# Own buffers and early x loads for the last four output tiles, and a store that accumulates onto the bias

### What is the reference?

```python
y = jnp.einsum('bte,ed->btd', jnp.concatenate([o_a, o_h], axis=-1), w_out) + b_out
r = (DEEPNORM_ALPHA * x + y).astype(jnp.float32)
mu = jnp.mean(r, axis=-1, keepdims=True)
var = jnp.mean(jnp.square(r - mu), axis=-1, keepdims=True)
r = (r - mu) * lax.rsqrt(var + LN_EPS) * ln_gain + ln_bias
return r.astype(x.dtype)          # x: (2, 8192, 1024) float32
```

### What does the change do?

Tiles 12 to 15 get four buffers of their own, in space where the projection's input `XT` lay. Their x is loaded in one go, ahead of the store of tile 8. Before the first store, the bias is written to the output rows of tiles 12 to 14. For these three tiles GpSimd leaves out the bias addition and issues itself a DMA that adds the buffer onto the output. Tile 15 keeps its two halves on VectorE.

```diff
+    LNB += [A(f"lnb{4 + i}", [128, DM], F32, at=x_at + 2 * 8192 + 4096 * i) for i in range(4)]
+    def lnb(k):
+        return LNB[k % 4 if k < 12 else k - 8]
...
 # resid(k), stats(k), rnorm(k) and GpSimd's product use lnb(k)
-                e.wait_ge(S[f"xn{k % 4}"], 16 * (k // 4 + 1))
+                e.wait_ge(S[f"xn{k % 4 if k < 12 else k - 8}"], 16 * (k // 4 + 1) if k < 12 else 16)
...
 # GpSimd
                     e.wait_ge(S["gga"], k + 1)
-                    e.tensor_tensor(out=b[:, :], in0=b[:, :], in1=LNP[:, DM:2 * DM], op=ALU.add).then_inc(S["gbi"], 1)
+                    if k < 12:
+                        e.tensor_tensor(out=b[:, :], in0=b[:, :], in1=LNP[:, DM:2 * DM], op=ALU.add).then_inc(S["gbi"], 1)
+                    else:
+                        if k == 12:
+                            e.wait_ge(S["bof"], 16 * 3)
+                        t = (k % 4) * 128
+                        e.dma_start(out=d_out[t:t + 128, :], in_=b[:, :], accum_op=ALU.add).then_inc(S[f"so{k - 8}"], 16)
...
 # SyncE
-            for k in range(15):
+            e.wait_ge(S["lnp"], 16)
+            for k in range(12, 15):
+                e.dma_start(out=d_out[(k % 4) * 128:(k % 4) * 128 + 128, :], in_=LNP[:, DM:2 * DM]).then_inc(S["bof"], 16)
+            for k in range(12):
                 t = (3 - k // 4) * 512 + (k % 4) * 128
+                if k == 8:
+                    e.wait_ge(S["pg"], 12)
+                    for i in range(12, 16):
+                        loadn(i)
                 e.wait_ge(S["gbi"], k + 1)
-                e.dma_start(out=d_out[t:t + 128, :], in_=LNB[k % 4][:, :]).then_inc(S[f"so{k % 4}"], 16)
-                if k + 4 < 16:
+                e.dma_start(out=d_out[t:t + 128, :], in_=lnb(k)[:, :]).then_inc(S[f"so{k % 4}"], 16)
+                if k + 4 < 12:
                     e.wait_ge(S[f"so{k % 4}"], 16 * (k // 4 + 1))
                     loadn(k + 4)
```

More of the change, by code:

```diff
@@ L190, in build_nc @@
              "gs gga gbi "
-             "vsc vto vsu vps vke vqe vat vst vvh vo vad vgt2 voh vr vb vag vga vbi").split()
+             "vsc vto vsu vps vke vqe vat vst vvh vo vad vgt2 voh vr vb vag vga vbi bof xn4 xn5 xn6 xn7 so4 so5 so6").split()
     with ExitStack() as es:
@@ L708, in rnorm @@
                 e.wait_ge(S["anm"], k + 1)
-                e.activation(out=LNB[k % 4][:, :], in_=LNB[k % 4][:, :], func=AF.Identity, scale=v[:, 14:15], bias=v[:, 15:16]).then_inc(S["arn"], 1)
+                e.activation(out=lnb(k)[:, :], in_=lnb(k)[:, :], func=AF.Identity, scale=v[:, 14:15], bias=v[:, 15:16]).then_inc(S["arn"], 1)
             for n in range(-2, 20):
@@ L977, in resid @@
             def resid(k):
-                v, b = MV[k % 2], LNB[k % 4]
+                v, b = MV[k % 2], lnb(k)
                 e.wait_ge(S["pY"], k + 1)
-                e.wait_ge(S[f"xn{k % 4}"], 16 * (k // 4 + 1))
+                e.wait_ge(S[f"xn{k % 4 if k < 12 else k - 8}"], 16 * (k // 4 + 1) if k < 12 else 16)
                 if k != 13:
@@ L1056, in _ @@
                 aggregate(k)
-            b = LNB[3]
+            b = lnb(15)
             e.wait_ge(S["arn"], 16)
@@ L1142, in _ @@
                 if 0 <= k < 16:
-                    b = LNB[k % 4]
+                    b = lnb(k)
                     if k == 0:
@@ L1196, in loadn @@
                 t = (3 - k // 4) * 512 + (k % 4) * 128
-                e.dma_start(out=LNB[k % 4][:, :], in_=d_xN[t:t + 128, :]).then_inc(S[f"xn{k % 4}"], 16)
+                e.dma_start(out=lnb(k)[:, :], in_=d_xN[t:t + 128, :]).then_inc(S[f"xn{k % 4 if k < 12 else k - 8}"], 16)
             e.wait_ge(S["pg"], 4)
@@ L1215, in _ @@
                 e.wait_ge(S["vbi"], half + 1)
-                e.dma_start(out=d_out[384:512, c:c + 512], in_=LNB[3][:, c:c + 512]).then_inc(S["so3"], 16)
+                e.dma_start(out=d_out[384:512, c:c + 512], in_=lnb(15)[:, c:c + 512]).then_inc(S["so3"], 16)
             for i in range(4):
-                e.wait_ge(S[f"so{i}"], 16 * (5 if i == 3 else 4))
+                e.wait_ge(S[f"so{i}"], 16 * (5 if i == 3 else 3))
+            for i in range(4, 7):
+                e.wait_ge(S[f"so{i}"], 16)
     return nc
```

### What did one profiled run look like?

One profiled execution on the slowest core, in us unless ns is written; L12 is line 12 of the kernel. 1 busy time (PEld: TensorE's weight loads), 2 busy tenths in 40 slices (PEclk: granted clock), 3 DMA queues, 4 the chain that ended last, 5 costly groups with the idle time before them and its releaser, 6 DMA issues.

```text
span 632.5 us, 11784 instructions; the slowest of 8 cores (628.4 to 632.5 us)
## 1 busy us (share of the span) xinstructions
PE 504.6 (80%) x3488; PEld 241.1 (38%) x3488; DVE 449.4 (71%) x773; ACT 416.3 (66%) x695; POOL 165.3 (26%) x140
## 2 busy tenths in 40 slices
PE   0789599988998767789999997557688998987890
PEld 0335244544444333344444443223334334333330
DVE  1223049898989985678888787457887888887574
ACT  2335468777877536578878885558877887874542
POOL 6000004122122140002111212001113446446476
PEclk9989889999999769999999998769899999998996
DMA  9999957731135591000000003800040221221324
GB/s 135 155 186 183 186 143 117 134 118 60 59 118 69 111 127 21 2 1 2 1 2 2 1 2 89 111 2 2 1 135 1 101 101 68 99 102 68 129 104 166
DMA packets 29806, 50.80 MB, mean 80 GB/s; under 512 B 1456, under 2 KB 23600, under 8 KB 29616
## 3 DMA queue, kind: packets, MB, share of 16 engines
q0 software_dynamic: 19808, 17.83, 21.0%
q1 hardware_dynamic: 9936, 32.22, 15.6%
HBM read 56.86 MB, written 8.39 MB: 103 GB/s over the span
## 4 chain that ended last, share of the span: by engine, by line
PE 35%; ACT 20%; DVE 16%; issue 14%; DMA 9%; POOL 3%; another core or an unknown queue 1%; DVEq 1%; ACTq 1%; POOLq 0%; SPq 0%
PE pr L228 13%; PE ps L228 11%; DMA xt<-xT 5%; PE pv L454 3%; ACT x L627 2%; ACT x L625 2%; DMA stg<-tab 2%; DVE y L870 2%; DVE p L805 2%; ACT sig L629 2%; ACT x L631 2%; ACT px L589 2%; DVE rb L813 2%; ACT lnb L709 2%; PE pv L302 2%
## 5 line engine op out<-in xcount | busy, mean ns | idle before, releaser
L228 PE MATMUL ps<-xt,w 128*128 128x512 bf16 x576 | 149.4, 406 | 0.0
L228 PE MATMUL pr<-xt,w 128*128 128x512 bf16 x384 | 93.5, 390 | 6.4 <-DMA w<-w_in 6.3
L228 PEld LDWEIGHTS ps<-xt,w 128*128 128x128 bf16 x576 | 57.3, 104 | 64.7 <-issue 16.6
L1089 POOL TENSOR_TENSOR rb<-tg,rb 128x512 f32<-128x512 f32 x16 | 28.9, 1808 | 188.8 <-DVE rb L813 188.8
L625 ACT ACTIVATE x<-ps,der 128x512 f32<-128x512 f32 x40 | 27.6, 690 | 69.2 <-PE ps L228 55.1
L1134 POOL TENSOR_TENSOR s<-yr,cm 128x384 bf16<-128x384 f32 x32 | 26.4, 826 | 141.1 <-DVE yr L944 141.1
L228 PE MATMUL pr<-w,xs 128*128 128x512 bf16 x160 | 38.5, 405 | 22.2 <-DMA w<-w_in 17.2
L813 DVE RECIPROCAL rb<-pv 128x256 f32<-128x256 f32 x32 | 55.8, 1746 | 0.0
L228 PEld LDWEIGHTS pr<-xt,w 128*128 128x128 bf16 x384 | 34.8, 99 | 48.5 <-issue 13.1
L1147 POOL TENSOR_TENSOR lnb<-lnb,lnp 128x1024 f32<-128x1024 f32 x15 | 35.3, 2352 | 67.6 <-ACT lnb L709 67.6
L589 ACT ACTIVATE px<-ps 128x928 f32<-128x928 f32 (+1 forms) x48 | 46.6, 971 | 7.6 <-PE ps L278 7.6
(11 more groups left out here) (124 smaller groups left out, 1041.8 us busy)
## 6 DMA issues: line engine op xcount, KB each, us to landing
stg<-tab SPq DMA_DIRECT2D x12, 896.0 KB, 5.8
w<-w_in POOLq DMA_DIRECT2D x8, 1024.0 KB, 15.4
lnb<-xN SPq DMA_DIRECT2D x16, 512.0 KB, 4.1
out<-lnb SPq DMA_DIRECT2D x15, 512.0 KB, 2.7
xt<-xT POOLq DMA_DIRECT2D x4, 1024.0 KB, 29.6
xt<-xT POOLq DMA_DIRECT2D x4, 512.0 KB, 11.9
w<-w_out POOLq DMA_DIRECT2D x2, 1024.0 KB, 13.9
vx<-vx SPq DMA_DIRECT2D x16, 120.0 KB
```

The costliest lines, as they stand in the source:

```text
L228: ins = e.matmul(out, lhsT=lhs(k), rhs=rhs(k), start=(k == 0), stop=(k == 7))
L1089: e.tensor_tensor(out=RB[u % 2][:, :], in0=TG[u % 3][:, :], in1=RB[u % 2][:, :], op=ALU.mult).then_inc(S["gpr"], 1)
```

### How long did it take before?

| what | value |
|---|---|
| median of three runs | 634.49 us |
| profiled execution: its own time / span of its slowest core | 634.09 / 632.5 us |
| spans of the eight cores | 628.4 to 632.5 us |
| busy PE / DVE / ACT / POOL | 80% / 71% / 66% / 26% |
| DMA: hardware queue / software queue | 32.22 MB / 17.83 MB |

### Did it help?

Change in run time: -0.37%.

The changed kernel took 632.68 us (median of seven runs) against 635.03 us for the kernel before, timed in the same round. The ratio is 0.9963 with a 95% interval of 0.995 to 0.9975: 2.35 us faster. Timed again later on beside the experiments it took 632.39 against 633.42 us, ratio 0.9978 (0.9961 to 0.9994). The profiled execution took 632.68 us, its slowest core spans 631.1 us; before it was 634.09 and 632.5 us.

A forecast was written before the change was run, and what follows sets the result against it. The prediction took the last 20 us, where only output tiles run, as what counts. Two gains of 1.8 us sum to 3.6 us, the accumulating store hidden or showing half a microsecond: 631.1 us, range 629.3 to 635.0.

The forecast's parts named there:

- The wait for x of the last tile goes: Last residual on VectorE: with x loaded early it starts some 0.2 us behind TensorE, at about 618.1, removing 1.8 us.
- The gain product takes 0.69 instead of 2.47 us: VectorE's first gain half at the end: GpSimd, without three additions, is through by about 623 us, removing 1.8 us.
- The two gains as separate terms of 1.8 us: Last 20 us: earlier residual and faster gain product, 1.8 us each, sum 3.6 us, all on the path.
- The bias stores and the early loads lie in stretches that have room: Three bias stores written ahead and x loaded early: both lie in stretches that have room, outside the 3.6 us sum.
- The accumulating store is hidden or shows by half a microsecond: GpSimd's last accumulating store, issued at about 622 us with about 6.5 us free: hidden or shows by half a microsecond.
- the forecast end of 628.9: End on VectorE's side after both gains, near 628.9 us, against which the last accumulating store's landing was held.
- An accumulating store of 512 KB at roughly 7 us: Landing of GpSimd's accumulating store: half the 13.9 us median of 1 MB software loads, 7 us, would roughly just fit.
- Slower if three such stores of 8 us queue up: Accumulating stores of about 8 us queue: third lands near 637 instead of 632.5, time about 639 us; slower 0.11.

### Why was the prediction right on the engines and short on the last store?

The main cause of the outcome: behind TensorE's last matmul the engines became 3.5 us shorter on the slowest core (VectorE ended 12.16 us behind TensorE before, 8.62 after), and 2.1 us of that went back, because the last accumulating store kept the DMA engines busy when the final two stores came: from VectorE's last addition to the end of the span it took 2.4 us before and 4.5 after. Over the eight cores the tail, from TensorE's end to the end of the span, shrank from a median of 14.43 to 13.16 us.

- *The wait for x of the last tile goes, worth 1.8 us.* Right on the core that it was read from. There the last residual started 1.93 us behind TensorE's end before; over the eight cores it was 1.1 to 2.0 us, median 1.38. After the change it was 0.17 us on all cores, so the typical worth was 1.2 us.
- *The gain product takes 0.69 instead of 2.47 us, worth 1.8 us.* Right in size. Before, on three cores GpSimd's last addition held up the first gain product, on the five others mainly the bias half behind it (2.64 us); either way VectorE's four last operations lost 1.7 to 2.1 us. VectorE's end was forecast near 626.5 us (628.9 less a landing of some 2.4) and came at 626.63. The Trainium skill, SBUF — State Buffer, section "Who interferes with whom", states that a VectorE instruction with two SBUF inputs contends with a GpSimd instruction that reads SBUF; the trace agrees: 0.69 us with GpSimd idle, 2.47 us beside its addition, while the residual, which reads one operand from PSUM, took 1.22 us beside GpSimd's operations in both kernels.
- *The two gains as separate terms of 1.8 us.* Right as a sum, since the change has both. Neither alone shortened the kernel: with only the own buffers and the early loads the ratio was 1.0015 (0.9999 to 1.0032), as GpSimd's additions held VectorE up by what it had won, and it still ended 11.6 us behind TensorE. With only the bias stores and the accumulating stores it was 1.0005 (0.9994 to 1.0017). There VectorE did end 1.1 us earlier by the median, but 0.9 us of it was lost again behind VectorE's end, and the load of x, in flight together with the first accumulating store, landed in 3.7 to 5.1 us instead of 3.2 to 4.1.
- *The bias stores and the early loads lie in stretches that have room.* No cost shows, but neither was timed by itself. With all three GpSimd stores plain and no bias written ahead the ratio was 0.9952 (0.9935 to 0.9968), with the bias written ahead and only the third store plain it was 0.9952 (0.9934 to 0.997).
- *The accumulating store is hidden or shows by half a microsecond.* This is the step that failed. It showed by 2.1 us. Two things were missed. First, the prediction has GpSimd done with tile 14 at about 623 us and yet issues that tile's store at about 622, before there is anything to store. The product ended at 623.24 us and the store was issued at 623.84. That left 5.1 us to the forecast end of 628.9, not 6.5 (and from 622 it would have been 6.9); with its landing of 5.6 us the store was in at 629.4 us, half a microsecond too late. Second, and this is the larger part, that landing was held against the forecast end, as if it mattered only once it came last. But the final two stores needed the DMA engines too, which were 93% busy from TensorE's end to VectorE's. They were issued at 625.3 and 626.7 us and landed in 4.8 and 4.0 us instead of 2.3. With only that third store made plain, and its bias left out, the final stores landed in 2.2 us again, the tail fell to a median of 11.19 us, and the ratio was 0.9952 (0.9934 to 0.997).
- *An accumulating store of 512 KB at roughly 7 us.* Near, 5.6 to 6.5 us on the slowest core, but partly by luck: half of a 1 MB software load makes 7 us of any software transfer of 512 KB, and the same store on the same queue without the add took 3.0 us. The Trainium skill, DMA: Bandwidth & Descriptors, section "Anatomy of one DMA — SWDGE (gpsimd) path", gives about 2.0 us plus the bytes at 436 GB/s; as an estimate that is 3.2 us for 512 KB, and the trace agrees for the plain store with 3.0. The accumulating one lies outside that rule.
- *Slower if three such stores of 8 us queue up.* It did not come to that: they were issued 3.9 us apart and landed in 5.6 to 6.5 us, so each overlapped the next. One after the other from the first issue at 616.05 us, three of 8 us would have ended at about 640, not 637.
- *The time.* 631.1 us was forecast, 632.68 measured. The range of 629.3 to 635.0 held it, but it also held the 634.49 of the kernel before, so that says little. Of the three outcomes the likeliest by the forecast, faster by over 0.5% (0.55), did not come; by both ratios it was within 0.5% (0.34). Against the 634.49 of then the forecast was a gain of 3.4 us, the measured ratio 0.9963 is 2.35. The tail alone explains 1.3 us of it (0.2%), and the second timing of the same kernel gave 0.9978 (0.9961 to 0.9994). Whether the rest of the first figure comes from anything ahead of the tail is open; the profiles cannot tell, since TensorE's end differs by 4 to 7.5 us between the cores of one execution.

### What carries over to other kernels?

Price a transfer that moves off the critical path also by the DMA engines' time, not only by its own landing: a store that ends before the last one can still stand in its way. An accumulating store spares an engine an addition, but here it paid only while nothing urgent followed within its landing. Making the last one plain took its 2.0 us of the tail away, but that run left the bias of that tile out; a way to add it without holding VectorE up was not tried. Where a wait is removed ahead of an operation that contends with a neighbour engine, see when that neighbour is done: here the early loads were worth nothing while GpSimd still added. And read more than the slowest core: the same 1.8 us lay in another operation on five of the eight.

### What did the runs show of the hardware?

- Adding in the DMA held the 16 engines for 68.7% of 17 us, the plain software store for 23.1% of 17 us, with 432 packets and 1.57 MB each: a factor of 3.0. On another core of the changed kernel (core 6) it was 61.0% of as long a stretch.
- A plain store of 512 KB landed in 3.0 us from GpSimd and in 2.6 to 2.7 us from SyncE. GpSimd spent 0.6 us on the issue of the plain one and 0.9 us on that of the accumulating one; its product behind the issue of an accumulating store took 2.65 us, behind that of a plain one 2.36.
- VectorE's gain or bias half, 512 columns with both operands in SBUF, took 0.69 us alone, 1.76 us when it met the second half of a GpSimd operation of 2.35 us, and 2.47 to 2.64 us when it began some 0.5 us behind the start of one. In each case it ended 0.55 us behind GpSimd's operation (622.99 against 622.44 us, 627.95 against 627.40, 625.73 against 625.18): what it cost was what GpSimd still had to do. A GpSimd operation that began while VectorE's half was running grew from 2.34 to 2.60 us or more (2.83 at most).
